# Gathered rows of two tables put side by side, with index and gate buffers used in turn

## The diff under test

The two tables are put side by side on the host, so that one gather per step brings 8 KB per partition, `w_u` row and `w_v` row together. There are seven places, each freed by the step's last matmul. Two index buffers and two gate buffers are used in turn by the tiles; the copies are gone, and the gathers of a tile wait for a quarter of its indices at a time (the last tile for all four). The dynamic DMA's descriptor scratch is set to 2,048 bytes of each partition.

```diff
-UN, VN, DN = 6, 5, 5
+SN, DN = 7, 5
-LEAD = 1
+QPICKS = 2 * TOPK
...
-        h2c = sb("h2c", D)
+        sam = sb("sam", 2 * D)
+        slot6 = sb("slot6", 2 * D)
...
-        idx_n = sb("idx_n", PICKS, I32)
-        idx_c = sb("idx_c", PICKS, I32)
-        gate_n = sb("gate_n", PICKS)
-        gate_c = sb("gate_c", PICKS)
+        idx = [sb("idx0", PICKS, I32), sb("idx1", PICKS, I32)]
+        gate = [sb("gate0", PICKS), sb("gate1", PICKS)]
...
-        ring = [big1[:, 2048 * i:2048 * (i + 1)] for i in range(4)] + [slot5[:, :]]
-        halves = [r[:, D * i:D * (i + 1)] for r in ring for i in range(2)]
-        u_ring = halves[0:2] + halves[4:7] + [h2c[:, :]]
-        v_ring = halves[2:4] + halves[7:10]
+        low = [big1[:, 2048 * i:2048 * (i + 1)] for i in range(4)]
+        ring = [low[0], low[1], slot6[:, :], low[2], low[3], slot5[:, :], sam[:, :]]
+        u_ring, v_ring = [r[:, 0:D] for r in ring], [r[:, D:2 * D] for r in ring]
...
-            def gather_u(t, k):
-                s = (t * PICKS + k) % UN
-                if k == 0:
-                    pool.wait_ge(idx_lo, n(idx_lo))
...
+            def gather(t, k):
+                s = (t * PICKS + k) % SN
+                if t < LAST and k % QPICKS == 0:
+                    pool.wait_ge(idx_ready, n(idx_ready))
+                if t == LAST and k == 0:
+                    pool.wait_ge(idx_ready, n(idx_ready, 5))
+                pool.wait_ge(row_free[s], n(row_free[s]))
+                pool.indirect_dma_start(ring[s], None, wuv,
+                                        bass.IndirectOffsetOnAxis(ap=idx[t % 2][:, k:k + 1], axis=0)
+                                        ).then_inc(row_landed[s], 16)
...
             def g_step(t, k, w, steps):          # TensorE
-                pe.wait_ge(v_landed[s], 16 * (use + 1))
+                pe.wait_ge(row_landed[s], 16 * (use + 1))
...
-                mm.then_inc(v_free[s] if k < steps - 1 else y_ready, 1)
+                mm.then_inc(row_free[s] if k < steps - 1 else y_ready, 1)
...
             def g_step(t, k, w):                 # ScalarE
-                act.sem_inc(u_free[u], 1)
...
-                    act.activation(gate_c[:, :], gate_n[:, :], ACT.Copy).then_inc(act_own, 1)
-                    act.wait_ge(act_own, n(act_own))
...
             def top_part(t, q, u):               # VectorE, u == 9
-                    dve.tensor_copy(idx_n[:, ks], pick1[:, ks]).then_inc(dve_own, 1)
+                    dve.tensor_copy(idx[t % 2][:, ks], pick1[:, ks]).then_inc(dve_own, 1)
                     dve.wait_ge(dve_own, n(dve_own))
+                    dve.sem_inc(idx_ready, 1)
...
-            def promote_lo(last=False):
-
-                half = slice(0, PICKS // 2)
-                dve.tensor_copy(idx_c[:, half], idx_n[:, half]).then_inc(dve_own, 1)
...
-            def promote(t, last=False):
-
-
-                for i in range(t * PICKS - LEAD, t * PICKS):
-                    dve.wait_ge(v_landed[i % VN], 16 * (i // VN + 1))
-                if not last:
-                    dve.tensor_copy(idx_c[:, PICKS // 2:], idx_n[:, PICKS // 2:]).then_inc(dve_own, 1)
-                    dve.wait_ge(dve_own, n(dve_own))
-                    dve.sem_inc(idx_hi, 1)
+            def promote(last=False):
+
                 dve.scalar_tensor_tensor(H[:, :], x1n, r2, g2w[:, :], ALU.mult, ALU.mult).then_inc(dve_own, 1)
...
-        wu=a["w_u"][0],
-        wv=a["w_v"][0],
+        wuv=np.concatenate([a["w_u"][0], a["w_v"][0]], 1),
...
-    nc = bacc.Bacc("TRN2", target_bir_lowering=False, num_devices=1)
+    nc = bacc.Bacc("TRN2", target_bir_lowering=False, num_devices=1, dynamic_dma_scratch_size=2048)
```

More of the change, by code:

```diff
@@ L110, in __init__ @@
         self.gate = self.top + tops
-        self.promote = self.gate + 1
         self.sample0, self.samplew = 0, 20
@@ L154, in build @@
 def build(nc, x, xT, g1T, w_in, gqk, cs, mt, mst, state, w_pool, b_poolT, scaleT, wqT, skT, g2T, g2b, lams,
-          rows01, w_out, subT, mask, mext, msam, ktc, vc, pages, wu, wv, iota,
+          rows01, w_out, subT, mask, mext, msam, ktc, vc, pages, wuv, iota,
           y_all, k_all, v_all, p_last, state_old):
@@ L186, in build @@
         diag = sb("diag", DN * P)
-        idx_n = sb("idx_n", PICKS, I32)
-        idx_c = sb("idx_c", PICKS, I32)
-        gate_n = sb("gate_n", PICKS)
-        gate_c = sb("gate_c", PICKS)
-        dots = sb("dots", UN)
-        gel = sb("gel", VN)
-        amp = sb("amp", VN)
+        idx = [sb("idx0", PICKS, I32), sb("idx1", PICKS, I32)]
+        gate = [sb("gate0", PICKS), sb("gate1", PICKS)]
+        dots = sb("dots", SN)
+        gel = sb("gel", SN)
+        amp = sb("amp", SN)
         iota16 = sb("iota16", TOPK)
@@ L245, in build @@
         QZ = diag[:, 0:P * (1 + HEADS)]
[L246 to L252, removed]
+        AZ = slot5[:, 0:P * (1 + 3 * HEADS)]
+        PT = slot5[:, P * (1 + 3 * HEADS):2 * D].rearrange("p (k n) -> p k n", k=3)
+        Ps = sam[:, 0:SW]
+        msam_sb = [sam[:, SW * g:SW * (g + 1)] for g in (1, 2)]
+        sam_kv = [low[3][:, 0:PAGES * 512], low[3][:, PAGES * 512:], low[2][:, PAGES * 512:]]
+        sam_q = low[2][:, 0:512].rearrange("p (h n) -> p h n", h=HEADS)
+        sam_o = sam[:, 0:ATT]
         add_o = e1[:, ATT:2 * ATT]
@@ L359, in build @@
         pt_ready = sem("pt_ready")
[L361 to L366, removed]
+        idx_ready = sem("idx_ready")
+        row_free = [sem(f"row_free{s}") for s in range(SN)]
+        row_landed = [sem(f"row_landed{s}") for s in range(SN)]
         dot_ready = sem("dot_ready")
@@ L541, in _ @@
             n.settle()
-            def gather_u(t, k):
-                s = (t * PICKS + k) % UN
-                if k == 0:
-                    pool.wait_ge(idx_lo, n(idx_lo))
[L547 to L568, removed]
+            def gather(t, k):
[8 more added lines that the diff above has]
+                                        ).then_inc(row_landed[s], 16)
+            for t in range(TILES):
+                for k in range(PICKS if t < LAST else PICKS // 2):
+                    gather(t, k)
         @block.tensor
@@ L833, in g_step @@
             def g_step(t, k, w, steps):
-                use, s = divmod(t * PICKS + k, VN)
+                use, s = divmod(t * PICKS + k, SN)
                 d = (t * PICKS + k) % DN
@@ L1000, in a_part @@
                     act.wait_ge(gexp_in, n(gexp_in))
-                    act.activation(gate_n[:, :], gate_n[:, :], ACT.Exp).then_inc(gexp_out, 1)
+                    act.activation(gate[t % 2][:, :], gate[t % 2][:, :], ACT.Exp).then_inc(gexp_out, 1)
             def g_step(t, k, w):
-                s, d = (t * PICKS + k) % VN, (t * PICKS + k) % DN
+                s, d = (t * PICKS + k) % SN, (t * PICKS + k) % DN
                 act.wait_ge(dot_ready, n(dot_ready))
-                u = (t * PICKS + k) % UN
-                act.activation(gel[:, s:s + 1], dots[:, u:u + 1], ACT.Gelu).then_inc(act_own, 1)
+                act.activation(gel[:, s:s + 1], dots[:, s:s + 1], ACT.Gelu).then_inc(act_own, 1)
                 act.wait_ge(act_own, n(act_own))
-                act.sem_inc(u_free[u], 1)
-                if t == 0 and k % (2 * TOPK) == 0:
-                    ks = slice(k, k + 2 * TOPK)
+                g = gate[t % 2]
+                if k == 0 or t == 0 and k % QPICKS == 0:
                     act.wait_ge(gate_ready, n(gate_ready))
-                    act.activation(gate_c[:, ks], gate_n[:, ks], ACT.Copy).then_inc(act_own, 1)
+                if k == 0 and w < P:
+                    act.activation(g[FOLD:ROWSF, 0:PICKS // 2], g[0:ROWS8, PICKS // 2:], ACT.Copy).then_inc(act_own, 1)
                     act.wait_ge(act_own, n(act_own))
-                if t > 0 and k == 0:
-                    act.wait_ge(gate_ready, n(gate_ready))
-                    act.activation(gate_c[:, :], gate_n[:, :], ACT.Copy).then_inc(act_own, 1)
-                    act.wait_ge(act_own, n(act_own))
[L1021 to L1025, removed]
+                act.activation(amp[:, s:s + 1], gel[:, s:s + 1], ACT.Copy, scale=g[:, k:k + 1])\
                     .then_inc(act_own, 1)
@@ L1030, in g_step @@
                 if old >= 0:
-                    act.wait_ge(v_free[old % VN], old // VN + 2)
+                    act.wait_ge(row_free[old % SN], old // SN + 2)
                 act.activation(diag[:, d * P:d * P + w], (ident if w == P else fold_id)[:, 0:w], ACT.Copy,
@@ L1039, in quarter_exp @@
                 act.wait_ge(gexp_in, n(gexp_in))
-                act.activation(gate_n[:, ks], gate_n[:, ks], ACT.Exp).then_inc(gexp_out, 1)
+                act.activation(gate[0][:, ks], gate[0][:, ks], ACT.Exp).then_inc(gexp_out, 1)
             for k in range(PICKS):
@@ L1068, in _ @@
             dve.sem_inc(y_stored, 1)
-            for s in range(2):
-                dve.sem_inc(u_free[s], 1)
-                dve.sem_inc(v_free[s], 1)
+            for s in range(3):
+                dve.sem_inc(row_free[s], 1)
```

(71 more changed lines are left out.)

## The computation

```python
def blk(xb):                                   # 128 rows
    q = (xb @ w_query).reshape(PEER_BLOCK, PEER_HEADS, 2, PEER_HALF)
    s = jnp.einsum('thcd,hcnd->thcn', q, sub_keys).astype(jnp.float32)
    sv, si = lax.top_k(s, PEER_TOPK)
    cand = ...                                 # sums of the two halves' scores
    cidx = ...                                 # si[0] * 128 + si[1]
    top, sel = lax.top_k(cand, PEER_TOPK)
    eidx = jnp.take_along_axis(cidx, sel, axis=-1)
    gate = jax.nn.softmax(top, axis=-1)
    a = jnp.einsum('td,thkd->thk', xb, w_u[eidx])
    a = jax.nn.gelu(a.astype(jnp.float32), approximate=False) * gate
    return jnp.einsum('thk,thkd->td', a.astype(xb.dtype), w_v[eidx])
```

## Baseline

| | before |
|---|---|
| time, median of 3 runs | 3518.34 us (3517.38 to 3519.73) |
| the profiled execution | span 3514.7 us (the page gives no other time of it) |
| TensorE busy | 3033.7 us, 86% |
| VectorE busy | 2188.9 us, 62% |
| ScalarE busy | 1419.0 us, 40% |
| GpSimd busy | 2084.3 us, 59% |
| gather queue | 313,344 packets, 1140.99 MB, 83.5% of 16 engines' span |
| all DMA | 1216.25 MB, mean 346 GB/s |
| gathers of `w_u`, `w_v`: issue to landing | 7.2 and 7.1 us (median) |

### Profiler output for the unedited kernel

One profiled execution on the slowest core, in us unless ns is written; L12 is line 12 of the kernel. 1 busy time (PEld: TensorE's weight loads), 2 busy tenths in 40 slices (PEclk: granted clock), 3 DMA queues, 4 the chain that ended last, 5 costly groups with the idle time before them and its releaser, 6 DMA issues.

```text
span 3514.7 us, 32059 instructions
## 1 busy us (share of the span) xinstructions
PE 3033.7 (86%) x7602; PEld 1297.5 (37%) x7602; DVE 2188.9 (62%) x5101; ACT 1419.0 (40%) x3904; POOL 2084.3 (59%) x2195
## 2 busy tenths in 40 slices
PE   7999777797889788979897989799979997889877
PEld 3445632342334233423342334244424442344311
DVE  2223267468557855785578658865886588456954
ACT  1221124533644364436433643364346433443332
POOL 0000045566776677667766777667766776566675
PEclk9999798999999999999999999999999999899999
DMA  5224459898999999999999999999999999899999
GB/s 204 84 79 154 134 222 347 316 379 334 409 410 395 357 410 409 389 358 409 409 390 358 409 409 390 358 403 408 397 361 392 407 385 362 318 363 398 358 401 367
DMA packets 342466, 1216.25 MB, mean 346 GB/s; under 512 B 39640, under 2 KB 40024, under 8 KB 342152
## 3 DMA queue, kind: packets, MB, share of 16 engines
q0 software_dynamic: 313344, 1140.99, 83.5%
q1 hardware_dynamic: 27904, 69.11, 5.6%
q10 hardware_dynamic: 1040, 4.19, 0.3%
HBM read 1200.28 MB, written 14.04 MB: 346 GB/s over the span
## 4 chain that ended last, share of the span: by engine, by line
PE 34%; DVE 31%; POOL 11%; DMA 9%; issue 8%; ACT 7%; DVEq 0%; ACTq 0%; SPq 0%; PEldq 0%
PE Y L841 16%; DVE big L1470 11%; POOL big L552 5%; DVE qpw L1304 4%; DMA big<-in_wv,idx_c 4%; POOL big L559 3%; PE Y L592 3%; PE S L772 3%; PE S L592 3%; DVE qpw L1301 3%; DVE h2c L1470 2%; POOL slot L559 2%; DVE work L1310 2%; DMA big<-in_wu,idx_c 2%; PE S L794 2%
## 5 line engine op out<-in xcount | busy, mean ns | idle before, releaser
L841 PE MATMUL Y<-big,diag 128*128 128x512 f32 (+1 forms) x2616 | 1299.0, 623 | 253.1 <-ACT diag L1032 164.0
L1470 DVE CUSTOM_DVE_ANT_0 big<-S,big 128x1024 f32<-128x1024 f32 x907 | 1103.6, 1224 | 559.7 <-DMA big<-in_wu,idx_c 528.9
L552 POOL DMA_INDIRECT big<-in_wu,idx_c x907 | 861.1, 949 | 568.0 <-issue 270.2
L841 PE MATMUL Y<-slot,diag 128*128 128x512 f32 (+1 forms) x1736 | 868.1, 626 | 165.8 <-ACT diag L1032 102.0
L841 PEld LDWEIGHTS Y<-big,diag 128*128 128x128 f32 (+1 forms) x2616 | 465.2, 190 | 986.0 <-issue 744.1
L559 POOL DMA_INDIRECT big<-in_wv,idx_c x654 | 621.8, 951 | 326.1 <-PE Y L841 217.8
L1008 ACT ACTIVATE gel<-dots 128x1 f32<-128x1 f32 x1088 | 219.1, 201 | 1351.7 <-DVE dots L1470 1327.0
L841 PEld LDWEIGHTS Y<-slot,diag 128*128 128x128 f32 (+1 forms) x1736 | 309.1, 191 | 651.9 <-issue 480.8
L559 POOL DMA_INDIRECT slot<-in_wv,idx_c x434 | 411.2, 948 | 217.7 <-PE Y L841 144.5
L1032 ACT ACTIVATE diag<-ident,amp 128x128 f32<-128x128 f32 x1024 | 411.2, 402 | 34.1
L1025 ACT ACTIVATE amp<-gel,gate_c 128x1 f32<-128x1 f32 x1088 | 320.6, 295 | 130.2 <-ACT gel L1008 3.4
(11 more groups left out here) (189 smaller groups left out, 2080.9 us busy)
## 6 DMA issues: line engine op xcount, KB each, us to landing
big<-in_wu,idx_c POOLq DMA_INDIRECT x907, 7.2
big<-in_wv,idx_c POOLq DMA_INDIRECT x654, 7.1
big<-in_w_in SPq DMA_DIRECT2D x8, 1024.0 KB, 11.3
big<-in_wqT SPq DMA_DIRECT2D x4, 2048.0 KB, 8.0
slot<-in_wv,idx_c POOLq DMA_INDIRECT x434, 7.2
big<-in_xT SPq DMA_DIRECT2D x9, 512.0 KB, 3.7
big<-in_x SPq DMA_DIRECT2D x9, 512.0 KB, 4.5
big<-in_mt SPq DMA_DIRECT2D x9, 512.0 KB, 5.3
```

The lines of the kernel that those rows point to most:

```text
L552: pool.indirect_dma_start(u_ring[s], None, wu, bass.IndirectOffsetOnAxis(ap=idx_c[:, k:k + 1], axis=0)).then_inc(u_landed[s], 16)
L841: mm = pe.matmul(Y[0:w, m * 512:(m + 1) * 512], diag[:, d * P:d * P + w], v_ring[s][:, m * 512:(m + 1) * 512], start=(k == 0), stop=(k == ...
L1470: dot = dve.tensor_tensor_reduce(out=u_ring[s], in0=H[:, :], in1=u_ring[s], scale=1.0, scalar=0.0, op0=ALU.mult, op1=ALU.add, accum_out=do ...
```

## Measured

New time over old: 0.9855, so faster.

| | before | after |
|---|---|---|
| time, median | 3519.03 us (3517.38 to 3519.74, 4 runs) | 3466.45 us (3459.73 to 3470.66, 4 runs) |
| ratio | | 0.9855, 95% interval 0.984 to 0.9869 |
| span of the profiled execution | 3514.7 us | 3468.8 us |

The kernel is 52 us faster, 1.45%. A later repetition gave 0.9836 (0.9814 to 0.9857). The prediction said 3,428 us, within 3,365 to 3,485: the sign and the range held, the middle was 38 us too low.

What follows compares the result with a forecast made beforehand. The prediction took the kernel, where the change acts, to be bound by the gather queue. It summed 3,518 - 55 (turn) - 20 (places) - 15 (rows) to about 3,428 us, range 3,365 to 3,485.

Steps and rivals of the forecast that it cites:

- the turn between tiles: At tile turns, indices ready some 30 steps ahead let gathers run through: 8 x 6.9 = 55 us saved.
- more places in the ring: Seven 8 KB places hold more transfers ahead of VectorE's lag: 2 to 3 us a tile, 20 us saved.
- longer rows: In the gathers' 2,791 us, an 8 KB row might move faster than two of 4 KB: 15 us counted.
- the hole in the gathers: Around the turn, engines deliver 12, 184 and 331 GB/s over 12 us: 6.9 us of transfer lost.
- a wait of 3.52 us: At the turn, VectorE sits 3.52 us for the last V row; no separate saving counted.
- The way to the other side: Descriptor room allowing only two gathers in flight: 3.6 us a step, kernel about 4,640 us; chance of slower 0.11.

## Afterwards

### Why the prediction held in sign but counted 38 us too much

The prediction forecast 3,428 us: 55 us from the turn between tiles (6.9 us of lost transfer, eight times), 20 us from more places in the ring, 15 us from longer rows. The change took 3,466.45 us against 3,519.03, a gain of 52 us. It lay well inside the range, which was 120 us wide; but two of the three terms did not come in as counted, and a cost was left out.

**What gained.** The largest part of the outcome is the turn, which shrank from 71.3 to 45.9 us over seven turns (VectorE's last two steps of a tile), 25.4 of the 45.9 us between the two profiled executions. The cause is that the V row of a tile's last step no longer stands behind a wait. Before, GpSimd issued this V gather behind the first U gather of the next tile, which stood 8.13 us for its indices. So that V row came late, and VectorE and TensorE both waited for it: VectorE 3.2 to 3.5 us at each of the seven turns, 23.2 us in all. The kernel before, at one turn:

```profile
1212.81 0.94 POOL L559 DMA_INDIRECT big<-in_wv,idx_c  x1 [0.30 <-issue]
...
1218.26 1.98 PE L841 MATMUL Y<-big,diag 128*128 128x512 f32 x4 [1.31 <-DMA big<-in_wv,idx_c]
```

After, U and V row of a step come in one gather. With the indices held back as before but U and V still joined, GpSimd stood 11.05 us and the turn still took 46.5 us, and the kernel gained 36 of its 3,516 us (3480.01). With six places instead of seven the turn took 45.9 us too, so the last place is not the reason. Whether separate gathers, with V issued ahead of the next tile's U, would do as well while indices come late was not run.

**The turn's term had only part of the reason.** The prediction priced the hole in the gathers, and let early indices close it: the gathers would run through the turn. They did not. GpSimd then stands 4.05 us for a free place, and 2.8 us of transfer are still lost at the turn looked at instead of 6.9; at the eighth turn it still waits 8.54 us for the last tile's indices. Early indices are worth 14 to 21 us (3480.01 us without them, ratio 0.9896, against 0.9855 and 0.9836 with them), part of which may be the load of the queries that is told next. The late V row, which the prediction saw as a wait of 3.52 us and did not price, is the other part. The two steps of the turn and the 16 behind it together gained 22.6 us over seven turns with the change; with 4 KB rows, beside which the load came in time, they gained 38.5 us, and with 8 KB rows and the queries loaded early 45.7 us (up to 12 of them from the rate, 18 steps a turn at 0.094 us). Seven times 6.9 us is 48. So the count was near where nothing else came in between.

**The cost left out is that longer rows delay other loads.** The rate was right and better than counted: 421 GB/s instead of 409 in full stretches, 80.9 us instead of 83.9 for 32 steps. But the sum took the other loads as unchanged. Beside 8 KB rows the load of the next tile's queries, 512 KB issued at the turn, lands 10.4 us after issue (median) instead of 7.2. In the late tiles, whose scores are longest, TensorE then waits for it (2.26 us at the turn to tile 6), its granted clock falls (0.86 over the first 16 steps of tile 6, against 0.96), VectorE waits for the scores, and the transfers fall to 347 GB/s. Loading the queries early into a buffer of their own brought the kernel to 3447.31 us (ratio 0.9804, interval 0.9788 to 0.9821): 18 us below the change by the first measurement of it (0.9855) and 11 us by the second (0.9836, whose interval just touches). With 4 KB rows the same edit gave nothing that can be told apart (3470.05 and 3466.47 us). So 8 KB rows are worth some 18 us by themselves, near the 15 counted, and pay back much of it: 6 to 13 us were left (0.9873 with 4 KB rows, with overlapping intervals).

The Trainium skill, "DMA: Bandwidth & Descriptors", in "Queues, rings and completion order", says that each DMA engine takes turns between the queues it has work for and drains a whole packet from one before it switches. By that rule a gather whose packets hold twice the bytes lets a load on another queue wait longer for its turns. Beside twice the bytes in a row the load did take 10.4 instead of 7.2 us. That the turns by packet are the reason is the page's word: no run here shows the engines' order, and the page's packet holds several descriptors, so it need not be what the profile counts (156,672 packets instead of 313,344 for the same bytes).

**The places did not pay where they were counted.** The prediction put 20 us on VectorE's lag while it chooses picks. That stretch did not shrink: steps 64 to 126 took 1188.9 us over seven tiles before and 1196.0 after, with VectorE 81% busy over that of tile 2 in both and up to 97% in windows of 10 us. Yet with six places instead of seven the kernel took 3493.48 us (ratio 0.9926): the seventh is worth some 25 us here, mostly in the first 16 steps after the turn and in steps 64 to 80, and the queries' load was late at every turn of that run. What the six and five smaller places of before were worth against seven joined ones was not isolated, and the effects do not add, since the late load and the depth of the ring meet at the same turn. With the queries early the kernel is 69 us below the one before, 21 short of the 90 forecast, which is about what was put on the places; that reading is an estimate.

**The way to the other side did not come.** The prediction named a descriptor room of 2,048 bytes that lets only two transfers be in flight. It did not limit the gathers: the DMA reached 421 GB/s, and the gathers landed 8.7 us after issue with seven places, more than two in flight at a step of 2.5 us.

### What to carry to other kernels

Where two gathers of different steps alternate in one engine's program, look at which transfer stands behind a wait that is not its own: taking it out from there can be worth more than satisfying the wait earlier (here 25 us at the turns, against 14 to 21). When a bulk stream is given longer rows, check every small load beside it: its landing time is part of the price, and it is paid where the load had just been in time. A wait removed is worth its length only where the next resource has room, and at the turn here the places had none; count each tile, not one tile times eight.

### What the runs showed of the hardware

- A gather of 128 rows costs GpSimd the same with rows of 8 KB (950 ns) as with 4 KB (949 ns).
- While rows of 8 KB were gathered the DMA moved 421 GB/s, with rows of 4 KB 409 GB/s, in stretches where its engines were full (shares of 1.01 and 1.03).
- The query load's landing has two levels beside 8 KB rows, 5.9 to 7.7 and 10.0 to 11.9 us in the two executions of the change, and which one a turn gets differs between executions; what decides it stays open. With six places it was 10.9 to 13.1 us at every turn. Beside 4 KB rows it was 6.5 to 9.1 us.
- TensorE's four matmuls of a step took 1.98 us, and 3.78 us right after it had stood 2.26 us for the queries, with a granted clock of 0.50 from 2587.8 to 2591.6 us, the 1.2 GHz of its two levels of 1.2 and 2.4 GHz.
